# Two weight units of a gated feed-forward layer taken as one on TensorE

## What was changed

For the pairs from the third of each layer on, the two calls of `wide_columns` (each: two high matmuls of block 0, sixteen low ones, fourteen high ones) become one call of `wide_pair`: four high matmuls of block 0, thirty-two low ones, then fourteen high ones of the gate unit and fourteen of the up unit. The waits for both units and for all four banks stand ahead of the first matmul of the pair. The first two pairs of each layer are as before.

```diff
+            def wide_pair(u, pair):
+
+                c = [slice(P * f, P * f + P) for f in range(2)]
+                hi = [high(u + k).rearrange("p (k n) -> p k n", k=KT) for k in range(2)]
+                lo = [low(u + k).rearrange("p (k n) -> p k n", k=KT) for k in range(2)]
+                for k in range(2):
+                    for f in range(2):
+                        nc.tensor.matmul(pair[k][:, f, :], hi[k][:, 0, c[f]], x2[:, 0, :], start=True, stop=False)
+                for k in range(2):
+                    for kt in range(KT):
+                        for f in range(2):
+                            nc.tensor.matmul(pair[k][:, f, 0:S], lo[k][:, kt, c[f]], xTh[:, kt, :], start=False,
+                                             stop=False)
+                for k in range(2):
+                    for kt in range(1, KT):
+                        for f in range(2):
+                            ins = nc.tensor.matmul(pair[k][:, f, :], hi[k][:, kt, c[f]], x2[:, kt, :], start=False,
+                                                   stop=kt == KT - 1)
+                    ins.then_inc(unit_done, 1)
+
...
                 def pair(q, i=None):
                     k = 0 if i is None else i
+                    if i is not None or q >= 2:
+
+                        wait_unit(u0 + 2 * q + 1, i)
+                        pe.wait_ge(sem("gate_read"), k * 2 + (p0 + q - 1))
+                        pe.wait_ge(sem("up_sum"), k * 2 + (p0 + q - 1))
+                        wide_pair(u0 + 2 * q, gate_up_banks(q))
+                        return
                     for c, read in ((0, "gate_read"), (1, "up_sum")):
                         u = u0 + 2 * q + c
```

## The program it belongs to

```python
D_MODEL, SEQ, D_FF = 1024, 256, 2816        # -(-(8 * D_MODEL) // (3 * 256)) * 256
...
    hf = rmsnorm(x, g_ffn_pre)
    ff = (jax.nn.silu(hf @ w_gate) * (hf @ w_up)) @ w_down
    x = x + rmsnorm(ff, g_ffn_post)
...
def swiglu(h, w1, w3, w2):
    return (jax.nn.silu(h @ w1) * (h @ w3)) @ w2
...
for layer in range(DEPTH_2):                 # DEPTH_2 = 2
    ...                                      # retention and sparse attention, or HGRN2
    h = rmsnorm_2(x, norm_ffn_g[layer])
    x = x + swiglu(h, ffn_w1[layer], ffn_w3[layer], ffn_w2[layer]).astype(x.dtype)
```

## Where the time went without the edit

| what | value |
|---|---|
| time, median of 3 runs (lowest, highest) | 1038.81 us (1038.52, 1039.95) |
| the profiled execution's own time | 1040.23 us |
| its span in the profile | 1038.1 us |
| TensorE (PE) busy | 1023.3 us, 99% |
| VectorE (DVE) busy | 737.2 us, 71% |
| ScalarE (ACT) busy | 521.4 us, 50% |
| PE's share of the chain that ended last | 93% |
| mean granted TensorE clock | 0.996 |
| PE, high blocks of the pairs (L1805), 882 matmuls | 211.9 us busy, 391 ns each |
| PE, low blocks (L1802), 1008 matmuls | 129.2 us busy, 282 ns each |
| DVE, low halves of the units (L971), 164 | 372.9 us busy, 2278 ns each |
| waits of PE between 205 and 326 us (the first layer's pairs) | none listed |

### One profiled run, no edit

One profiled execution on the slowest core, in us unless ns is written; L12 is line 12 of the kernel. 1 busy time (PEld: TensorE's weight loads), 2 busy tenths in 40 slices (PEclk: granted clock), 3 DMA queues, 4 the chain that ended last, 5 costly groups with the idle time before them and its releaser, 6 DMA issues.

```text
span 1038.1 us, 17117 instructions
## 1 busy us (share of the span) xinstructions
PE 1023.3 (99%) x6908; PEld 913.7 (88%) x6908; DVE 737.2 (71%) x946; ACT 521.4 (50%) x673; POOL 31.6 (3%) x49
## 2 busy tenths in 40 slices
PE   8999999999999999999999999999999999999997
PEld 7998898788888879999788888889999988888885
DVE  6987664568778545888768788646788767788842
ACT  6875474554354436865453444435544354444531
POOL 1100100000000001000000000001000100000000
PEclk9999999999999999999999999999999999999998
DMA  9844463255555746434235545655444235545531
GB/s 350 339 132 151 164 224 122 81 183 194 188 184 172 274 162 266 167 136 146 87 129 195 197 162 202 243 203 182 167 160 155 90 127 201 200 162 202 190 135 41
DMA packets 27292, 183.41 MB, mean 177 GB/s; under 512 B 3200, under 2 KB 3472, under 8 KB 6112
## 3 DMA queue, kind: packets, MB, share of 16 engines
q1 hardware_dynamic: 25056, 175.01, 47.2%
q0 software_dynamic: 1744, 7.16, 1.9%
q10 hardware_dynamic: 432, 0.37, 0.1%
HBM read 181.48 MB, written 1.05 MB: 176 GB/s over the span
## 4 chain that ended last, share of the span: by engine, by line
PE 93%; DVE 3%; ACT 2%; issue 1%; DMA 1%; POOL 0%; SPq 0%; DVEq 0%; ACTq 0%
PE GT L1805 10%; PE D L1805 9%; PE GT L1765 9%; PE GT L1767 9%; PE GT L1766 9%; PE D L1767 7%; PE D L1765 7%; PE D L1766 7%; PE GT L1802 6%; PE D L1802 5%; PE GT L1799 1%; PE D L2475 1%; PE D L1799 1%; PE GT L1977 1%; DVE s_wlo L971 1%
## 5 line engine op out<-in xcount | busy, mean ns | idle before, releaser
L971 DVE TENSOR_TENSOR s_wlo<-s_raw,s_whi 128x2048 fp32r<-128x2048 f32 x164 | 372.9, 2278 | 177.6 <-ACT s_whi L487 177.0
L487 ACT ACTIVATE s_whi<-s_raw 128x2048 fp32r<-128x2048 f32 x164 | 308.2, 1903 | 90.6 <-PE D L1767 68.6
L1805 PE MATMUL GT<-s_x,s_whi 128*128 128x512 f32 x462 | 111.0, 391 | 0.0
L1765 PE MATMUL D<-s_whi,s_hTh 128*128 128x512 f32 x264 | 103.2, 391 | 0.0
L1767 PE MATMUL D<-s_whi,s_hTl 128*128 128x512 f32 x264 | 103.1, 391 | 0.0
L1766 PE MATMUL D<-s_wlo,s_hTh 128*128 128x512 f32 x264 | 103.1, 391 | 0.0
L1805 PE MATMUL D<-s_x,s_whi 128*128 128x512 f32 x420 | 100.9, 391 | 0.0
L1765 PE MATMUL GT<-s_x,s_whi 128*128 128x256 f32 x352 | 99.9, 284 | 0.0
L1805 PEld LDWEIGHTS GT<-s_x,s_whi 128*128 128x128 f32 x462 | 84.7, 189 | 16.1
L1766 PE MATMUL GT<-s_x,s_whi 128*128 128x256 f32 x352 | 98.5, 280 | 0.0
L1767 PE MATMUL GT<-s_x,s_wlo 128*128 128x256 f32 x352 | 98.4, 280 | 0.0
(11 more groups left out here) (385 smaller groups left out, 1742.8 us busy)
## 6 DMA issues: line engine op xcount, KB each, us to landing
s_raw<-in_stream SPq DMA_DIRECT2D x164, 1024.0 KB, 4.8
s_gb<-in_rows POOLq DMA_DIRECT2D x4, 512.0 KB, 4.2
s_xn<-in_x SPq DMA_DIRECT2D x2, 512.0 KB, 4.2
s_raw<-in_stream SPq DMA_DIRECT2D x4, 256.0 KB, 6.9
s_y<-in_mem POOLq DMA_DIRECT2D x1, 1024.0 KB, 10.2
s_w<-in_cmpw POOLq DMA_DIRECT2D x1, 1024.0 KB, 11.4
s_poolm<-in_poolm POOLq DMA_DIRECT2D x1, 768.0 KB, 13.5
s_retd<-in_retm POOLq DMA_DIRECT2D x1, 768.0 KB, 7.0
```

Source lines behind the costliest of these rows:

```text
L487: nc.scalar.activation(high(u, n), raw[:, u % RING, 0:n], ACT.Copy)\
L971: nc.vector.tensor_tensor(low(u, n), raw[:, u % RING, 0:n], high(u, n), ALU.subtract)\
L1765: nc.tensor.matmul(out_, sh, mh, start=start, stop=False)
L1805: ins = nc.tensor.matmul(o[:, f, :], hi[:, kt, c[f]], x2[:, kt, :], start=False, stop=kt == KT - 1)
```

## Timing with the edit

New time over old: 1.0034, so close to no change.

| what | before | after |
|---|---|---|
| time, median of 7 runs each | 1039.5 us (1038.52 to 1041.75) | 1043.33 us (1042.6 to 1044.23) |
| ratio, 95% interval | | 1.0034 (1.0025 to 1.0044) |
| profiled execution: time, span | 1040.23 us, 1038.1 us | 1043.33 us, 1041.1 us |
| TensorE busy | 1023.3 us | 1025.3 us |
| VectorE, ScalarE busy | 737.2, 521.4 us | 736.9, 521.1 us |

The kernel became slower by 0.34%, by more than its noise. The first three runs of the kernel before had a median of 1038.81 us, all seven 1039.5 us.

A forecast was written before the change was run, and what follows sets the result against it. TensorE was taken as the bound where the change acts. Waits of 2.1 us over three layers plus 0.6 us of restarting made 2.7 us, giving 1041.5 us, 0.26% slower, range 1039.9 to 1042.8 us.

The forecast's parts named there:

- VectorE's loop runs at its own pace and drifts behind TensorE by 0.25 us a pair: Pairs 2 to 10 of a layer: VectorE's splits take 11.33 us a pair against TensorE's 11.08 us, losing 0.25 us each.
- The lateness of the last up half: At pair 10, the up unit's low half comes 0.76 us late in the first layer, 0.69 us in the third.
- 0.2 us for starting again: TensorE restarting after a wait: 0.2 us a layer, 0.6 us in all, from a 188 ns weight load no longer hidden.
- Only the last three pairs wait: In each layer the last three pairs wait for the up half, together about 0.7 us, 2.1 us over three layers.
- The order of the matmuls has nothing to win: In each changed pair the same 64 matmuls are moved and none removed, so the new order gains nothing.
- The time, 1041.5 us, with a range up to 1042.8 us: Whole kernel: 1041.5 us, 0.26% slower, range 1039.9 to 1042.8 us; slower was given 0.65.
- the path's 2.7 us: Over three layers, 2.1 us of waits and 0.6 us of restarting lie on the path, and nothing behind gives them back.
- The strongest way to the other side: VectorE's loop starts or runs 0.1 us a pair earlier, waits vanish, time stays 1038.9 us; within 0.2% was given 0.30.

## Afterwards

### Why the prediction named the cause and missed the time

The kernel became slower because TensorE now needs the low half of a pair's up unit 5.5 us earlier, at the pair's start, while VectorE makes these halves in a loop of 11.33 us a pair, slower than TensorE's 11.04 us. In each feed-forward layer the last pair cannot begin before its up half is ready. That adds 0.94, 0.89 and 0.89 us to the three layers, 2.7 us. With the changed order of matmuls, but the up half awaited 2.8 us later, the kernel took 1039.14 us, ratio 0.9996; with the old order and only the waits moved to the pair's head it took 1043.04 us, ratio 1.0041. The change itself measured 1.0034 (1.0025 to 1.0044), and 1.0023 (1.0014 to 1.0032) when it was run again on a second chip.

The steps of the prediction, one by one:

- *VectorE's loop runs at its own pace and drifts behind TensorE by 0.25 us a pair.* Right. It is ScalarE that gives the loop its length: VectorE waits 2.5 us a pair for a high half that ScalarE makes behind the SiLU. With the high half made ahead of the SiLU, the changed kernel took 1038.56 us, ratio 0.9993, and no pair waited. The same turn in the kernel before gave 1.0001.
- *The lateness of the last up half, 0.76 us in the first layer and 0.69 us in the third, and 0.2 us for starting again, is the loss of a layer.* Right in kind, and right in its sum: 0.96 and 0.89 us against 0.94 and 0.89 us. With only the last pair of each layer changed the first and third layer still took 117.37 and 117.40 us, as with all pairs changed. But the two terms are not of the size that was given to them, and that their sum came out is in part luck. The lateness was taken against the start that the chain of waits gives for the last pair, 315.74 us; the timeline of TensorE has that pair's first matmul 0.16 us earlier, at 315.58 us, and against that the half was 0.92 us late. In the changed kernel the last pair began 0.98 us later in the layer than before (106.33 us against 105.35 us after pair 0's up unit was begun; 0.93 us later in the third layer). From its start to the down projection it took 11.04 us, no more than a pair that did not wait. Its opening was 0.14 us slower (1.04 us to the first low product instead of 0.90 us), and the low products behind it gave that back. So starting again cost nothing that stayed in these two layers. Elsewhere 0.12 or 0.13 us stayed: with the old order of matmuls, and in the third layer when the change was profiled again (11.17 us for the pair). The weight loads show the slower opening. In the changed kernel the first load of pair 2 began 0.23 us ahead of its matmul at 227.18 us, that of the last pair at the same time as its matmul at 316.80 us:

```profile
226.95 0.87 PEld L1816 LDWEIGHTS GT<-s_x,s_whi 128*128 128x128 f32 x4
...
316.80 0.76 PEld L1816 LDWEIGHTS GT<-s_x,s_whi 128*128 128x128 f32 x4 [0.54 <-DVE s_wlo L971]
```

The Trainium skill, TensorE: Matmul & The Clock Gate, section "Step-by-step: what each phase is for", says that TensorE pulls weight loads ahead of matmuls in flight. The two rows agree with it: the load ran ahead where TensorE did not wait, and could not run ahead at the pair that did.

- *Only the last three pairs wait.* Wrong: in the first layer pairs 6 to 10 did. The half is needed 0.16 us before the start that the chain of waits gives, and TensorE was a little faster than assumed, so the small waits began earlier. That shifts the loss among the pairs and does not enlarge it, since the last up half sets the end.
- *The order of the matmuls has nothing to win.* Wrong in the small. A pair that waits for nothing takes 11.04 us and not 11.08 us, and where all waits were gone the first and third layer took 116.13 us instead of 116.43 us and the second, from its pair 2 on, 99.42 us instead of 99.72 us. That is 0.9 us over three layers in the traces; the ratios of those two kernels, 0.9996 and 0.9993, do not show it clear of noise. In the change this is swallowed: TensorE is ready earlier for halves that come no earlier.
- *The time, 1041.5 us, with a range up to 1042.8 us.* This is the step that failed. The measured median was 1043.33 us. It was the addition of the path's 2.7 us to a base of 1038.81 us, the median of three runs. Over seven runs the base was 1039.5 us, in later runs 1039.54 us on one chip and 1040.5 us on another, and single executions of the kernel before lay between 1038.47 and 1042.04 us. The difference of the medians was 3.8 us, that of the two profiled spans 3.0 us. By the intervals of the ratios (0.25% to 0.44%, and 0.14% to 0.32% when repeated) the predicted 0.26% holds both times, but the range was drawn as if the base were exact. The missing 1.8 us is 0.7 us of base and 1.1 us between the medians that the path did not hold and that did not come back when the change was run again. The scatter of the base comes in good part from a fall of TensorE's clock that some executions have (last section); where the 1.1 us came from stays open.

The strongest way to the other side, that a loop of VectorE faster by 0.1 us a pair would let the waits vanish, did not come about by itself: the splits in the changed kernel lie at the same places relative to the layer's start. It came only when ScalarE was made to give the high half ahead of the SiLU, which shortened the loop to 11.05 us.

The Trainium skill, Perfetto Trace Analysis, section "Optimization Strategy" under the performance opportunities, reads a gap that repeats on the engine that should be full as a possible sign of too few buffers. Here such gaps repeated from pair to pair, and the measurement decides otherwise: with the same buffers, moving one instruction of an engine that is busy for half of the time removed them.

### What to carry to other kernels

When a reordering takes several producers' results at once, compare the time at which the last of them is ready with the new time of need, at the end of the loop and not at its beginning: a slack of 1.2 us was eaten by 0.25 us a pair. Take the time of need from the first matmul and the first weight load in the timeline: the chain of waits put it 0.16 us too late here. The cost is then the lateness of the last item, however many items carry the dependence. An engine that is 71% busy can still be the slower loop, if its round contains a wait on another engine's queue order; look for the wait in its round before counting its work. A predicted difference of 0.3% needs a range for the base as well, drawn from the scatter of more than three runs.

### What the runs showed of the hardware

Runs of one kernel scatter here by more than 1 us, in good part for a reason that has nothing to do with the change. The mean granted TensorE clock of the 20 us from 420 to 440 us was 0.91 in four of the eight profiled executions: the kernel before, the change, the change with the later wait for the up half, and the kernel before with ScalarE's order turned (the high half of the next gate unit ahead of the SiLU). It was 1.00 in the four others. By stretches, the kernel before (columns: stretch, its length, busy time and instructions of TensorE, of its weight loads, VectorE, ScalarE and GpSimd, granted clock, DMA share, GB/s):

```profile
428.00:432.00 4.00, 3.56 (x48) 3.34 (x48) 3.90 (x19) 3.93 (x5) 0.00 (x0) 0.99 0.91 317
432.00:436.00 4.00, 4.00 (x24) 3.96 (x23) 3.72 (x20) 3.77 (x17) 0.00 (x0) 0.58 0.34 139
436.00:440.00 4.00, 4.00 (x36) 3.74 (x36) 3.86 (x8) 0.13 (x1) 0.00 (x0) 1.00 0.02 6
```

The changed kernel with ScalarE's order turned, whose work lies at nearly the same times there:

```profile
428.00:432.00 4.00, 3.56 (x48) 3.33 (x47) 3.88 (x19) 3.95 (x4) 0.00 (x0) 1.00 0.90 326
432.00:436.00 4.00, 4.00 (x35) 3.99 (x34) 3.74 (x19) 3.70 (x17) 0.00 (x0) 1.00 0.30 119
436.00:440.00 4.00, 4.00 (x37) 3.71 (x35) 3.86 (x8) 1.55 (x3) 0.00 (x0) 1.00 0.01 2
```

In the four microseconds at a mean of 0.58, most of them at the lower of the two levels (1.2 GHz), the kernel before issued 24 matmuls where the other issued 35. TensorE had been busy for 3.56 of the 4 us ahead in both, so its busy time does not tell why the clock fell in one and not in the other.

What the fall costs can be read around it, from the start of the first layer's down projection to the start of the second layer's pair 2, where no pair is changed. This took 221.01 to 221.18 us in the four executions with the fall and 219.58 to 219.83 us in the four without. In the two profiled executions of the change itself it took 221.01 us with the fall and 219.81 us without, 1.2 us of the 1.5 us between their spans (1041.1 and 1039.6 us).

The mean clock of a whole execution tells the two kinds apart in these eight: 0.996 or 0.997 with the fall, 0.998 or 0.999 without. By that sign 15 of the 27 executions of the kernel before on one chip had it, with a median of 1040.13 us, and 12 had not, with 1039.12 us; on a second chip it was 16 with 1040.59 us and 3 with 1039.52 us. So a median of this kernel shifts by up to 1 us with the mix. On the second chip the change took 1043.24 us with the fall (7 executions) and 1041.67 us without (4), so at like clock it cost 2.65 and 2.15 us, near the 2.7 us of the waits. The first comparison is not explained by it: the change took 1043.76 us with the fall (4) and 1043.31 us without (3), which is 1.6 us more than it took without the fall on the second chip, and for the seven runs of the kernel before beside them the clock is not known. The 1.1 us between the 3.8 us of those medians and the 2.7 us of the waits stays open.
